# A weight ring of sixteen 1 MB slots in place of eight 2 MB slots, on eight cores

## The chip, the cores and the metric

The kernel runs on one Trainium2 chip, on all 8 of its cores at once. The cores share nothing but the chip: each computes 32 of the 256 positions, and each reads all weights from memory for itself. The metric is the device time of the slowest core, in microseconds (us).

## The reference

One layer of a hybrid streaming encoder in float32 over 256 positions with a model width of 2048. A convolution group and a state-space group work side by side on one input projection, their results are joined by an output projection, and a gated feed-forward network of width 5632 follows.

```python
h = rmsnorm(x, norm_mix_pre)
proj = h @ w_in                                  # 2048 x 5136
c_a, c_g, z, xbc, dt_raw = split(proj)
u = silu(layernorm(causal_conv31(c_a * sigmoid(c_g))))
xs, bm, cm = split(silu(causal_conv4(xbc)))
y = ssd_chunked(xs, softplus(dt_raw + dt_bias), -exp(a_log), bm, cm) + xs * d
y = grouped_rmsnorm(y * silu(z)) * ssd_norm_w
x = x + rmsnorm(concat(u, y) @ w_out)            # 2048 x 2048
h = rmsnorm(x, norm_ffn_pre)
f = (silu(h @ w_gate) * (h @ w_up)) @ w_down     # 2 of 2048 x 5632, 5632 x 2048
x = x + rmsnorm(f)
```

## The kernel before

Each core takes a window of 256 positions that ends with its own 32 and is filled up with zeros at the front. It normalises the window, transposes it into `x_t` (lines 712 and 356, 721 for the small dt projection), and then works through the weights in one fixed order. All weights pass once through one ring in on-chip memory.

**The stream.** The list `stream` (from line 238) names every transfer of weights in order. The ring has `SLOTS = 8` slots of `UNIT = 4096` columns of float32 by 128 partitions, so a slot holds 2 MB. A full unit is one transfer of 128 rows of 16 KB, a row for each partition, and lies in memory as one contiguous block. The order is:

- the mix stage, in `MIX_ORDER`: a block unit (two blocks of 128 columns of B or xs) followed by two GLU units, four times over; then two C units, a block unit, four Z units and the last block unit: 6 block, 8 GLU, 2 C and 4 Z units;
- 8 units of `w_out`;
- 48 units of the feed-forward network's gate and up weights in three passes (`PASSES`) of 512, 512 and 384 columns for each of four column tiles. A unit is one chunk of 128 rows of both matrices; in the first two passes it holds 2 MB, in the third 1.5 MB with rows of 12 KB;
- 20 units of `w_down`, then 3 transfers of 1 MB (`w_last`), then 2 of 0.5 MB (`w_end`), so the end of the stream is already cut finer than its middle.

**SyncE** (lines 281 to 288) issues the two halves of the window, the dt weights and then the whole stream. From the ninth unit on it waits, ahead of each transfer, for `multiplied` to reach `n - SLOTS + 1`: unit n is issued once unit n - 8 has been multiplied. Each slot has a semaphore of its own, `unit_loaded[n % SLOTS]`.

**TensorE** waits in `unit(n)` for the semaphore of the slot, multiplies all that the unit holds, and the last matmul adds one to `multiplied`. Products: line 766 for the blocks, 744 for GLU, 754 for C, 821 for Z, 884 (`row_product`) for `w_out` and `w_down`, 942 for gate and up. Between them it runs the transposes and small matmuls of the convolutions and of the state-space part; their places are written out by hand after units of `MIX_ORDER`.

**ScalarE and VectorE** take finished banks. They wait for `multiplied` at the unit that ends a product, and in two places for a semaphore that TensorE raises in the middle of a unit: `first_block` (raised at line 767, awaited at line 373: the first of the two blocks of a unit) and `gate_done` (raised at line 945, awaited at line 472: the gate half of the last chunk of a pass, ahead of the up half). The row norm of the mix output and the turn into `h_t` (lines 447 to 671, 893 and 918) stand between `w_out` and the feed-forward stage, and the final norm with the store behind `w_end`.

## Time and profile before

| | us |
|---|---|
| median of 2 runs | 612.44 |
| lowest and highest of them | 611.56, 613.32 |
| the profiled execution, its own time | 610.13 |
| span of its slowest core (core 4) | 608.4 |
| spans of the other cores | 600.8 to 608.3 |

The span is the time from the first to the last instruction of one core; 1.7 us of the execution's own time lie outside it. The page and the rows below are of core 4 unless they name another. "PE" is TensorE's matmuls, "PEld" its weight loads, "SPq" SyncE's queue of DMA issues, "DMA share" the mean busy share of the core's 16 DMA engines.

### The profile page before, as it was taken

What the parts mean: (1) busy time and instruction counts of PE and PEld (TensorE: products, weight loads), DVE (VectorE), ACT (ScalarE), POOL (GpSimd) and SP (SyncE); (2) the same over time, 40 slices, a digit from 0 to 9 for tenths busy, and PEclk for the clock granted to TensorE, in tenths of its full rate; (3) what the DMA queues carried; (4) which work ended last, traced back from release to release, by engine and by line L of the source; (5) the groups of instructions that cost most, each with busy time, mean ns of one, the idle gap of its engine ahead of it and who ended that gap; (6) DMA issues with size and microseconds to landing.
All of it is one profiled execution on the core that took longest, in us unless ns stands there. A gap on an engine that the chain in (4) does not pass through costs nothing.

```text
span 608.4 us, 5545 instructions; the slowest of 8 cores (600.8 to 608.4 us)
## 1 busy us (share of the span) xinstructions
PE 387.3 (64%) x2541; PEld 171.2 (28%) x2541; DVE 63.5 (10%) x117; ACT 54.2 (9%) x107; POOL 5.5 (1%) x26
## 2 busy tenths in 40 slices
PE   1999999999964646465565555555534655555445
PEld 1758667587611101010010100011100212222122
DVE  0341011475201000000000000000000000000001
ACT  3242011311411100000000000000000100000000
POOL 3000000000000000000000000000000000000000
PEclk9999999999986775756567557676786757667767
DMA  8999999999999999999999999999999999999992
GB/s 241 330 335 331 348 333 339 338 335 323 344 338 340 336 345 336 343 338 336 340 337 338 343 336 338 338 336 342 341 336 346 339 337 343 341 339 333 338 333 96
DMA packets 15583, 200.49 MB, mean 330 GB/s; under 512 B 1732, under 2 KB 2244, under 8 KB 2632
## 3 DMA queue, kind: packets, MB, share of 16 engines
q1 hardware_dynamic: 15120, 199.50, 97.2%
q10 hardware_dynamic: 440, 0.64, 0.5%
q8 instruction: 20, 0.33, 0.2%
q14 instruction: 3, 0.02, 0.0%
HBM read 199.87 MB, written 0.26 MB: 329 GB/s over the span
## 4 chain that ended last, share of the span: by engine, by line
DMA 68%; PE 29%; ACT 1%; DVE 1%; issue 0%; DVEq 0%; SPq 0%
DMA ring<-in_w_ffn 35%; DMA ring<-in_w_down 22%; PE ps L766 14%; DMA ring<-in_w_out 5%; PE ps L744 5%; DMA ring<-in_w_end 4%; PE ps L942 3%; PE ps L884 2%; DMA x_rows<-in_x_win 2%; PE ps L821 1%; PE ps L754 1%; PE ps L789 1%; ACT x_t L356 0%; ACT xs_t L345 0%; PE ps L721 0%
## 5 line engine op out<-in xcount | busy, mean ns | idle before, releaser
L942 PE MATMUL ps<-ring,h_t 128*32 128x512 f32 (+1 forms) x768 | 142.6, 886 | 123.9 <-DMA ring<-in_w_ffn 123.1
L884 PE MATMUL ps<-ring,hid_t 128*32 128x256 f32 x704 | 71.9, 578 | 62.6 <-DMA ring<-in_w_down 60.5
L942 PEld LDWEIGHTS ps<-ring,h_t 128*32 128x32 f32 x768 | 26.5, 143 | 236.7 <-DMA ring<-in_w_ffn 184.6
L766 PE MATMUL ps<-x_t,ring 128*128 128x256 f32 x384 | 84.8, 381 | 0.0
L766 PEld LDWEIGHTS ps<-x_t,ring 128*128 128x128 f32 x384 | 72.4, 190 | 12.0 <-issue 2.5
L884 PEld LDWEIGHTS ps<-ring,hid_t 128*32 128x32 f32 x704 | 30.2, 155 | 104.7 <-DMA ring<-in_w_down 53.9
L681 DVE TENSOR_TENSOR hidden<-ps,silu_gate 128x512 f32<-128x512 f32 (+1 forms) x3 | 1.9, 647 | 266.2 <-PE ps L942 266.2
L744 PE MATMUL ps<-ring,x_t 128*64 128x512 f32 x128 | 28.3, 595 | 0.0
L475 ACT ACTIVATE silu_gate<-ps 128x512 f32<-128x512 f32 (+1 forms) x3 | 1.7, 561 | 239.3 <-PE ps L942 239.3
L884 PE MATMUL ps<-ring,y_t 128*32 128x512 f32 x64 | 11.8, 876 | 10.7 <-DMA ring<-in_w_out 10.7
L572 DVE SCALAR_TENSOR_TENSOR xs_t<-x_pad,par,xs_t 128x256 f32<-128x256 f32 x24 | 11.6, 485 | 47.7 <-ACT x_pad L378 47.1
L688 DVE TENSOR_TENSOR scaled<-ps,post_g 128x256 f32<-128x256 f32 x2 | 0.8, 425 | 134.4 <-ACT sq_work L447 134.4
L447 ACT ACTIVATE sq_work<-ps 128x256 f32<-128x256 f32 (+1 forms) x3 | 1.4, 454 | 148.7 <-PE ps L884 148.7
L712 PE MATMUL ps<-ident,x_rows 128*128 128x128 f32 x32 | 5.8, 356 | 13.7 <-DVE x_rows L493 13.7
L744 PEld LDWEIGHTS ps<-ring,x_t 128*64 128x64 f32 x128 | 8.8, 137 | 17.7 <-issue 17.7
L545 DVE TENSOR_TENSOR taps_prod<-u_near,par 128x992 f32<-128x992 f32 x8 | 9.5, 1190 | 3.5 <-ACT u_near L406 3.3
L549 DVE TENSOR_REDUCE u<-taps_prod 128x32 f32<-128x992 f32 x8 | 9.5, 1186 | 0.3
L712 PEld LDWEIGHTS ps<-ident,x_rows 128*128 128x128 f32 x32 | 5.2, 190 | 14.1 <-issue 13.2
L376 ACT ACTIVATE xs_t<-ps,par 128x256 f32<-128x256 f32 x8 | 4.5, 564 | 46.7 <-PE ps L766 46.7
L821 PE MATMUL ps<-ring,x_t 128*32 128x256 f32 x128 | 7.5, 381 | 0.0
L884 PEld LDWEIGHTS ps<-ring,y_t 128*32 128x32 f32 x64 | 2.2, 134 | 18.8 <-DMA ring<-in_w_out 14.2
L884 PE MATMUL ps<-ring,u 128*32 128x512 f32 x64 | 7.5, 595 | 0.0
(149 smaller groups left out, 144.0 us busy)
## 6 DMA issues: line engine op xcount, KB each, us to landing
ring<-in_w_ffn SPq DMA_DIRECT2D x32, 2048.0 KB, 46.5
ring<-in_w_down SPq DMA_DIRECT2D x20, 2048.0 KB, 46.4
ring<-in_w_ffn SPq DMA_DIRECT2D x16, 1536.0 KB, 35.1
ring<-in_w_glu SPq DMA_DIRECT2D x8, 2048.0 KB, 36.1
ring<-in_w_out SPq DMA_DIRECT2D x8, 2048.0 KB, 32.1
ring<-in_w_blocks SPq DMA_DIRECT2D x6, 2048.0 KB, 31.9
ring<-in_w_z SPq DMA_DIRECT2D x4, 2048.0 KB, 27.9
ring<-in_w_c SPq DMA_DIRECT2D x2, 2048.0 KB, 31.9
```

Source lines behind the costliest of these rows:

```text
L376: act.activation(dst, src, ACT.Identity, bias=pcol("xb", i), scale=pcol("xw", i * TAPS4 + TAPS4 - 1)).then_inc(x_first, 1)
L545: dve.tensor_tensor(taps_prod[:, :, :], windows(u_near[:, b, at:at + 1], [1, OWN], [1, TAPS]), pcol("dw_w", b * TAPS, TAPS).unsqueeze(1).t ...
L549: dve.tensor_reduce(u[:, b, :], taps_prod[:, :, :], AXIS_X, ALU.add).then_inc(conv_done, 1)
L572: dve.scalar_tensor_tensor(dst, x_pad[:, m % 2, k:k + WIN], pcol("xw", i * TAPS4 + k), dst, ALU.mult, ALU.add).then_inc(x_tap, 1)
L712: last = pe.transpose(ps[:, q, i * P:(i + 1) * P], x_rows[:, h, (k0 + i) * P:(k0 + i + 1) * P], ident[:, :])
L744: last = pe.matmul(near_tile(NB * g + b, j), x_t[:, k, WIN - NEAR:WIN], w[:, i, g, b, j, :], start=(k == 0), stop=(k == KC - 1))
L754: last = pe.matmul(near_tile(C_BANK, j)[:, 0:CW], x_t[:, k, WIN - NEAR:WIN], w[:, i, j, :], start=(k == 0), stop=(k == KC - 1))
L766: last = pe.matmul(ps[:, block_bank(m), 0:WIN], w[:, b, k, :], x_t[:, k, :], start=(k == 0), stop=(k == KC - 1))
L789: last = pe.matmul(ps[:, LN_BANK, at:at + OWN], mean_w[:, :], src[:, b, :], start=(b == 0), stop=(b == CB - 1))
L821: last = pe.matmul(tile(Z_BANK, j)[:, 0:GPT * GW], x_t[:, k, WIN - OWN:WIN], w[:, i, j * GPT * GW:(j + 1) * GPT * GW], start=(k == 0), sto ...
L884: last = pe.matmul(tile(bank, j)[:, 0:width], chunk, w[:, i, j, b, :], start=(first and i == 0), stop=(final and i == len(chunks) - 1))
L942: last = pe.matmul(tile(pass_banks(i)[g], j)[:, 0:width], h_t[:, k, :], w[:, q, g, j, :], start=(k == 0), stop=(k == KC - 1))
```

## The change

The ring keeps its size and becomes sixteen slots of 2048 columns (1 MB). Every full unit now comes by two transfers, of the first and of the second half of its columns. The arrays in memory stay as they are, so a transfer takes 8 KB (6 KB in the third pass) out of each row, and the rows lie 16 KB (12 KB) apart. `w_last` and `w_end` keep their size and take a slot each, as before. Each half has a slot and a semaphore of its own, TensorE waits for each half, and each half's last matmul adds one to `multiplied`. SyncE issues half n once half n - 16 is multiplied. The semaphores `first_block` and `gate_done` go: the half's count says the same. The matmuls and their order are the same in every stage. The diff, cut to its core (the other edits put `halves_done(...)` where an index of a unit stood):

```diff
-SLOTS = 8
+HALF = UNIT // 2
+SLOTS = 16
...
-DOWN_PARTS = [(ROW_K, (0, 1))] * DOWN_FULL + [(1, (0, 1))] * DOWN_SINGLE + [(1, (0,)), (1, (1,))]
...
-        ring = keep("ring", [P, SLOTS, UNIT])
+        ring = keep("ring", [P, SLOTS, HALF])
...
-        unit_loaded = [sem(f"unit_loaded{i}") for i in range(SLOTS)]
+        half_loaded = [sem(f"half_loaded{i}") for i in range(SLOTS)]
...
-        first_block = sem("first_block")
...
-        stream = [({"glu": w_glu, "c": w_c, "block": w_blocks, "z": w_z}[kind][n], UNIT) for kind, n in MIX_ORDER]
+        def halves(src, size):
+            return [(src[:, 0:size // 2], size // 2), (src[:, size // 2:size], size // 2)]
+        stream = [part for kind, n in MIX_ORDER
+                  for part in halves({"glu": w_glu, "c": w_c, "block": w_blocks, "z": w_z}[kind][n], UNIT)]
-        stream += [(w_out[n], UNIT) for n in range(OUT_UNITS)]
+        stream += [part for n in range(OUT_UNITS) for part in halves(w_out[n], UNIT)]
-        for w, (_, width), k in zip(w_ffn, PASSES, PASS_K):
+        for w, (_, width) in zip(w_ffn, PASSES):
-            stream += [(w[n], k * 2 * TILES * width) for n in range(KC // k)]
+            stream += [part for k in range(KC) for part in halves(w[k], 2 * TILES * width)]
-        stream += [(w_down[n], UNIT) for n in range(DOWN_FULL)]
+        stream += [part for n in range(DOWN_FULL) for part in halves(w_down[n], UNIT)]
-        stream += [(w_end[half], D // 2) for half in range(2)]
+        stream += [(w_end[part], D // 2) for part in range(2)]
+        def halves_done(kind, n, b=1):
+            return 2 * AT[kind, n] + b + 1
...
-                sp.dma_start(ring[:, n % SLOTS, 0:size], src).then_inc(unit_loaded[n % SLOTS], 16)
+                sp.dma_start(ring[:, n % SLOTS, 0:size], src).then_inc(half_loaded[n % SLOTS], 16)
...
-                if m % 2:
-                    act.wait_ge(multiplied, AT["block", m // 2] + 1)
-                else:
-                    act.wait_ge(first_block, m // 2 + 1)
+                act.wait_ge(multiplied, halves_done("block", m // 2, m % 2))
...
-            def unit(n):
-                pe.wait_ge(unit_loaded[n % SLOTS], 16 * (n // SLOTS) + 16)
+            def half(n):
+                pe.wait_ge(half_loaded[n % SLOTS], 16 * (n // SLOTS) + 16)
...
-                w = unit(AT["glu", n]).rearrange("p (k g b j c) -> p k g b j c", k=GLU_K, g=2, b=NB, j=NT)
-                for i in range(GLU_K):
-                    k = GLU_K * n + i
+                for i in range(2):
+                    k = 2 * n + i
+                    w = half(2 * AT["glu", n] + i).rearrange("p (g b j c) -> p g b j c", g=2, b=NB, j=NT)
-                                last = pe.matmul(near_tile(NB * g + b, j), x_t[:, k, WIN - NEAR:WIN], w[:, i, g, b, j, :],
+                                last = pe.matmul(near_tile(NB * g + b, j), x_t[:, k, WIN - NEAR:WIN], w[:, g, b, j, :],
-                last.then_inc(multiplied, 1)
+                    last.then_inc(multiplied, 1)
-                w = unit(AT["c", n]).rearrange("p (k j c) -> p k j c", k=C_K, j=NT)
-                for i in range(C_K):
-                    k = C_K * n + i
-                    for j in range(NT):
-                        last = pe.matmul(near_tile(C_BANK, j)[:, 0:CW], x_t[:, k, WIN - NEAR:WIN], w[:, i, j, :],
-                                         start=(k == 0), stop=(k == KC - 1))
-                last.then_inc(multiplied, 1)
+                for q in range(2):
+                    w = half(2 * AT["c", n] + q).rearrange("p (k j c) -> p k j c", k=C_K // 2, j=NT)
+                    for i in range(C_K // 2):
+                        k = C_K * n + C_K // 2 * q + i
+                        for j in range(NT):
+                            last = pe.matmul(near_tile(C_BANK, j)[:, 0:CW], x_t[:, k, WIN - NEAR:WIN], w[:, i, j, :],
+                                             start=(k == 0), stop=(k == KC - 1))
+                    last.then_inc(multiplied, 1)
-                w = unit(AT["block", n]).rearrange("p (b k c) -> p b k c", b=2, k=KC)
+                    w = half(2 * AT["block", n] + b).rearrange("p (k c) -> p k c", k=KC)
-                        last = pe.matmul(ps[:, block_bank(m), 0:WIN], w[:, b, k, :], x_t[:, k, :], start=(k == 0), stop=(k == KC - 1))
-                    last.then_inc(multiplied if b else first_block, 1)
+                        last = pe.matmul(ps[:, block_bank(m), 0:WIN], w[:, k, :], x_t[:, k, :], start=(k == 0), stop=(k == KC - 1))
+                    last.then_inc(multiplied, 1)
...
-                w = unit(AT["z", n]).rearrange("p (k c) -> p k c", k=Z_K)
-                for i in range(Z_K):
-                    k = Z_K * n + i
-                    for j in range(TILES):
-                        last = pe.matmul(tile(Z_BANK, j)[:, 0:GPT * GW], x_t[:, k, WIN - OWN:WIN],
-                                         w[:, i, j * GPT * GW:(j + 1) * GPT * GW], start=(k == 0), stop=(k == KC - 1))
-                last.then_inc(multiplied, 1)
+                for q in range(2):
+                    w = half(2 * AT["z", n] + q).rearrange("p (k c) -> p k c", k=Z_K // 2)
+                    for i in range(Z_K // 2):
+                        k = Z_K * n + Z_K // 2 * q + i
+                        for j in range(TILES):
+                            last = pe.matmul(tile(Z_BANK, j)[:, 0:GPT * GW], x_t[:, k, WIN - OWN:WIN],
+                                             w[:, i, j * GPT * GW:(j + 1) * GPT * GW], start=(k == 0), stop=(k == KC - 1))
+                    last.then_inc(multiplied, 1)
...
-            def row_product(n, chunks, banks, width, first, final):
-                w = unit(n)[:, 0:len(chunks) * len(banks) * TILES * width]
-                w = w.rearrange("p (k j b c) -> p k j b c", k=len(chunks), j=TILES, b=len(banks))
-                for i, chunk in enumerate(chunks):
-                    for b, bank in enumerate(banks):
-                        for j in range(TILES):
-                            last = pe.matmul(tile(bank, j)[:, 0:width], chunk, w[:, i, j, b, :], start=(first and i == 0),
-                                             stop=(final and i == len(chunks) - 1))
+            def row_product(n, chunk, banks, width, first, final):
+                w = half(n)[:, 0:len(banks) * TILES * width].rearrange("p (j b c) -> p j b c", j=TILES, b=len(banks))
+                for b, bank in enumerate(banks):
+                    for j in range(TILES):
+                        last = pe.matmul(tile(bank, j)[:, 0:width], chunk, w[:, j, b, :], start=first, stop=final)
...
-                row_product(AT_OUT + n, [u[:, k, :] if k < CB else y_t[:, k - CB, :] for k in range(ROW_K * n, ROW_K * (n + 1))],
-                            [OUT_BANK], RW, n == 0, n == OUT_UNITS - 1)
+                for k in (2 * n, 2 * n + 1):
+                    row_product(AT_OUT + k, u[:, k, :] if k < CB else y_t[:, k - CB, :], [OUT_BANK], RW, k == 0, k == KC - 1)
...
-            for i, ((_, width), ku) in enumerate(zip(PASSES, PASS_K)):
+            for i, (_, width) in enumerate(PASSES):
-                for n in range(KC // ku):
-                    w = unit(AT_FFN[i] + n)[:, 0:ku * 2 * TILES * width].rearrange("p (k g j c) -> p k g j c", k=ku, g=2, j=TILES)
-                    for q in range(ku):
-                        k = ku * n + q
-                        for g in range(2):
-                            for j in range(TILES):
-                                last = pe.matmul(tile(pass_banks(i)[g], j)[:, 0:width], h_t[:, k, :], w[:, q, g, j, :],
-                                                 start=(k == 0), stop=(k == KC - 1))
-                            if k == KC - 1 and g == 0:
-                                last.then_inc(gate_done, 1)
-                    last.then_inc(multiplied, 1)
-                    if i and n == 1:
+                for k in range(KC):
+                    for g in range(2):
+                        w = half(AT_FFN[i] + 2 * k + g)[:, 0:TILES * width].rearrange("p (j c) -> p j c", j=TILES)
+                        for j in range(TILES):
+                            last = pe.matmul(tile(pass_banks(i)[g], j)[:, 0:width], h_t[:, k, :], w[:, j, :],
+                                             start=(k == 0), stop=(k == KC - 1))
+                        last.then_inc(multiplied, 1)
+                    if i and k == 1:
-            last_chunks = PASSES[-1][1] // P * TILES
-            k = 0
-            for n, (chunks, halves) in enumerate(DOWN_PARTS):
-                if n == 1:
+            early = len(DOWN_ORDER) - PASSES[-1][1] // P * TILES
+            for k, chunk in enumerate(DOWN_ORDER):
+                if k == 2:
-                ready = len(PASSES) if k + chunks > len(DOWN_ORDER) - last_chunks else len(PASSES) - 1
-                if n == 0 or ready == len(PASSES):
-                    pe.wait_ge(hid_ready, ready)
-                row_product(AT_DOWN + n, [hid_t[:, c, :] for c in DOWN_ORDER[k:k + chunks]],
-                            [DOWN_BANKS[half] for half in halves], RW // 2, n == 0,
-                            k + chunks == len(DOWN_ORDER))
-                if halves[-1] == 1:
-                    k += chunks
+                if k == 0:
+                    pe.wait_ge(hid_ready, len(PASSES) - 1)
+                if k == early:
+                    pe.wait_ge(hid_ready, len(PASSES))
+                if k < len(DOWN_ORDER) - 1:
+                    row_product(AT_DOWN + k, hid_t[:, chunk, :], DOWN_BANKS, RW // 2, k == 0, False)
+                else:
+                    for part in range(2):
+                        row_product(AT_DOWN + k + part, hid_t[:, chunk, :], [DOWN_BANKS[part]], RW // 2, False, True)
```

## Rows read from the trace of the kernel before

**Rows 1.** The page: span, rates in 40 slices, the DMA queue's packets, MB, share.
```profile
span 608.4 us, 5545 instructions; the slowest of 8 cores (600.8 to 608.4 us)
...
GB/s 241 330 335 331 348 333 339 338 335 323 344 338 340 336 345 336 343 338 336 340 337 338 343 336 338 338 336 342 341 336 346 339 337 343 341 339 333 338 333 96
...
q1 hardware_dynamic: 15120, 199.50, 97.2%
```

**Rows 2.** Windows of core 4 by stage: busy us of each engine, granted clock, DMA share, GB/s.
```profile
22.00:162.00 140.00, 140.00 (x800) 99.38 (x796) 48.03 (x87) 32.12 (x60) 0.00 (x0) 1.00 1.00 336
162.00:197.00 35.00, 21.03 (x200) 5.88 (x192) 4.43 (x10) 4.55 (x12) 0.00 (x0) 0.83 1.00 341
...
205.00:434.00 229.00, 125.69 (x648) 23.16 (x640) 1.38 (x2) 2.39 (x4) 0.00 (x0) 0.64 1.00 339
```

**Rows 3.** The page: the chain of waits that ended last, by engine.
```profile
DMA 68%; PE 29%; ACT 1%; DVE 1%; issue 0%; DVEq 0%; SPq 0%
```

**Rows 4.** Timeline of TensorE, two neighbouring gate and up units; in brackets the idle time before.
```profile
227.61 3.64 PE L942 MATMUL ps<-ring,h_t 128*32 128x512 f32 x16 [2.61 <-DMA ring<-in_w_ffn]
233.81 3.64 PE L942 MATMUL ps<-ring,h_t 128*32 128x512 f32 x16 [2.56 <-DMA ring<-in_w_ffn]
```

**Rows 5.** The page's DMA issues, full units: median us from issue to landing.
```profile
ring<-in_w_ffn SPq DMA_DIRECT2D x32, 2048.0 KB, 46.5
ring<-in_w_down SPq DMA_DIRECT2D x20, 2048.0 KB, 46.4
ring<-in_w_ffn SPq DMA_DIRECT2D x16, 1536.0 KB, 35.1
...
ring<-in_w_z SPq DMA_DIRECT2D x4, 2048.0 KB, 27.9
```

**Rows 6.** Windows of core 4, then of core 6: 2 MB, then 1.5 MB transfers.
```profile
210.00:385.00 175.00, 95.23 (x452) 16.42 (x444) 0.69 (x1) 1.19 (x2) 0.00 (x0) 0.63 1.00 338
400.00:440.00 40.00, 21.02 (x148) 5.12 (x148) 0.00 (x0) 0.60 (x1) 0.00 (x0) 0.71 1.00 340
...
210.00:385.00 175.00, 94.15 (x456) 16.55 (x460) 0.69 (x1) 1.19 (x2) 0.00 (x0) 0.61 1.00 341
400.00:440.00 40.00, 19.04 (x128) 4.29 (x128) 0.00 (x0) 0.00 (x0) 0.00 (x0) 0.71 1.00 343
```

**Rows 7.** Windows of core 4 at the start, then at the end of the stream.
```profile
0.00:10.00 10.00, 0.00 (x0) 0.00 (x0) 0.00 (x0) 2.23 (x3) 4.07 (x24) 1.00 0.77 190
10.00:13.00 3.00, 0.00 (x0) 0.00 (x0) 1.35 (x2) 1.55 (x3) 0.00 (x0) 1.00 1.02 314
...
595.00:598.00 3.00, 3.00 (x33) 1.42 (x25) 0.00 (x0) 0.00 (x0) 0.00 (x0) 0.50 0.37 154
598.00:600.00 2.00, 1.15 (x20) 0.51 (x16) 0.00 (x0) 0.00 (x0) 0.00 (x0) 0.99 0.13 53
600.00:602.00 2.00, 1.35 (x24) 0.68 (x24) 0.00 (x0) 0.00 (x0) 0.00 (x0) 1.00 0.08 31
```

**Rows 8.** All issues of the ring: ns each, minimum/median/maximum; time to landing.
```profile
L286 SPq DMA_DIRECT2D ring<-in_w_ffn x48: 327/328/328, 163.5 to 430.9; - x48
...
L286 SPq DMA_DIRECT2D ring<-in_w_blocks x6: 327/464/1606, 2.2 to 111.5; - x6
...
DMA to landing us min/median/max: 18.5/42.1/56.9
```

**Rows 9.** Timeline of TensorE across units of the mix stage, and at its end.
```profile
104.33 7.09 PE L744 MATMUL ps<-ring,x_t 128*64 128x512 f32 x32
111.24 3.62 PE L754 MATMUL ps<-ring,x_t 128*64 128x256 f32 x32
...
172.34 1.92 PE L884 MATMUL ps<-ring,y_t 128*32 128x512 f32 x16 [0.61 <-DMA ring<-in_w_out]
```

**Rows 10.** Timeline of TensorE behind the last full units, on to the last matmuls.
```profile
593.07 6.08 PE L884 MATMUL ps<-ring,hid_t 128*32 128x256 f32 x64 [4.76 <-DMA ring<-in_w_down]
...
602.95 0.64 PE L884 MATMUL ps<-ring,hid_t 128*32 128x256 f32 x8 [0.59 <-DMA ring<-in_w_end]
```

More of the change, by code:

```diff
@@ L226, in build @@
         x_new, h_scaled, h_turned, h_ready = sem("x_new"), sem("h_scaled"), sem("h_turned"), sem("h_ready")
-        gate_done, gate_silu, hid_made = sem("gate_done"), sem("gate_silu"), sem("hid_made")
+        gate_silu, hid_made = sem("gate_silu"), sem("hid_made")
         hid_turned, hid_ready, out_made = sem("hid_turned"), sem("hid_ready"), sem("out_made")
@@ L400, in _ @@
                 conv_block_act(m)
-            act.wait_ge(multiplied, AT["glu", GLU_UNITS - 1] + 1)
+            act.wait_ge(multiplied, halves_done("glu", GLU_UNITS - 1))
             act.activation(gate_buf[:, :], ps[:, NB:2 * NB, :].rearrange("p b n -> p (b n)"), ACT.Sigmoid).then_inc(gate_sig, 1)
@@ L407, in _ @@
                            ps[:, GLUT_BANK, :].rearrange("p (c j t) -> p c j t", j=NT, t=NEAR), ACT.Copy).then_inc(near_taken, 1)
-            act.wait_ge(multiplied, AT["c", C_UNITS - 1] + 1)
+            act.wait_ge(multiplied, halves_done("c", C_UNITS - 1))
             act.activation(c_row[:, :], ps[:, C_BANK, 0:CW], ACT.Copy).then_inc(c_taken, 1)
@@ L420, in _ @@
             xs_take(2)
-            act.wait_ge(multiplied, AT["z", Z_UNITS - 1] + 1)
+            act.wait_ge(multiplied, halves_done("z", Z_UNITS - 1))
             act.activation(z_silu[:, :], ps[:, Z_BANK, 0:GPT * GW], ACT.Silu).then_inc(z_act, 1)
@@ L471, in _ @@
             for i, (_, width) in enumerate(PASSES):
-                act.wait_ge(gate_done, i + 1)
+                act.wait_ge(multiplied, AT_FFN[i] + 2 * KC - 1)
                 if i >= 2:
```

## The prediction, written before the changed kernel ran

> **What bounds the kernel now.** I read the page's head and its rates first, then windows by stage, the chain of waits, TensorE's timeline, and last the DMA issues with their time to landing. The page shows the DMA queue with packets in flight for 97.2% of the span and a rate that, from the second slice to the last but one, stays between 323 and 348 GB/s whatever the engines do [rows 1]. The windows say it stage by stage: in the mix stage TensorE is busy for all 140 of 140 us, in the feed-forward stage for 126 of 229, and the DMA share is 1.00 and the rate 336 to 341 GB/s in both [rows 2]. The chain of waits puts 68% on DMA and 29% on PE [rows 3]. The 29% mislead: in the mix stage TensorE is full, but the transfers behind it never stop for it, so the stream of 199.5 MB is the longer of the two from end to end. At TensorE's timeline one sees the stream as a metronome: a unit every 6.20 us (227.61 to 233.81), of which 3.64 are matmuls and 2.56 are waiting for the next landing [rows 4]; 2.097 MB in 6.20 us is 338 GB/s.
>
> A sum for the profiled execution: 1.9 MB have come by 10 us (10 us at 190 GB/s [rows 7]); the other 197.6 MB at 338 GB/s take 585 us and end at 595. From 595 to 602 the engines run out one after another, at shares of 0.37, 0.13 and 0.08 [rows 7]. The last eight matmul records begin at 602.95 [rows 10] and 5.4 us of sum, root, scaling and store lead to 608.4 [rows 1]; with 1.7 us outside the span that is the execution's 610.1. The median of the runs is 612.4, which is 2.3 more; I work out changes on the first and add them to the second.
>
> **The change part by part.** It moves no byte less, so it can act in four ways only: on the rate of the 585 us, on whether the queue ever empties, on the start, and on the end.
>
> *Waits of TensorE.* A unit's first half can be multiplied when it has landed, some 3.1 us before the second. In the feed-forward stage one stall of 2.6 us per unit [rows 4] becomes two of about 1.3. That removes nothing from the path: what is late next is the second half, at the same moment as the unit now. At the lower clock a half costs 3.64 / 2 = 1.82 us, which is under the 3.1 us between landings, so a lower clock from shorter bursts is hidden too; without that cover, above 3.1 us for a half, TensorE would set the pace. In the mix stage there are 20 units and so 20 waits more on a TensorE that is never idle. Between a GLU and a C unit, across a wait for a landed slot, the timeline shows no idle time (104.33 + 7.09 ends after 111.24 [rows 9]), so 0; at the most, a tenth of a us each, 2 us of TensorE. Behind such a wait stand the matmuls alone, and whoever waits for these banks. The 2 us would be swallowed before 172.34, where TensorE has already stood idle 0.61 us for a weight [rows 9]: at most 1.4 us reach anything, and the stream does not feel them, as the next part shows. 0 us, bounds 0 and +1.4.
>
> *Release of slots and the depth of the queue.* A transfer lands 46.5 us after its issue in the feed-forward stage [rows 5]: at 338 GB/s that is 15.7 MB in flight out of 16.8 MB of ring. The shortest landing in the whole kernel is 18.5 us [rows 8], 6.2 MB. So the queue has never been nearer to empty than three units, even while the mix stage's TensorE holds slots. Returning a slot after 1 MB and not after 2 adds about half a MB in flight on average to a queue that isn't short of it: 0 us.
>
> *SyncE's issues.* 80 units of 2 MB and 16 of 1.5 MB become 192 transfers, 96 more. An issue takes 0.328 us when the queue runs, up to 1.606 at the start [rows 8]. One 1 MB half drains in 3.1 us, so even the dearest issue is twice as quick as the drain; filling sixteen slots at that price takes 26 us, and the bytes in them 50. 0 us; what it costs if it isn't hidden is a rival below.
>
> *The rate with smaller transfers and cut rows.* This is the uncertain term. Each row of 16 KB is now read as two pieces of 8 KB in two transfers, with a gap of 8 KB between neighbours. No weight transfer of before reads cut rows, so I bound it. The nearest rows are the third pass's transfers of 1.5 MB with rows of 12 KB: they run at 340 GB/s where 2 MB ones ran at 338 on core 4, and at 343 against 341 on core 6 [rows 6]. Per MB that is 0.64 transfers against 0.48, a step of 0.16; the change makes it 0.95, a step three times as long. If the step to 1.5 MB had cost 1 GB/s (I allow that much against the +2 seen, for single slices differ by more), three would cost 3 GB/s, 0.9% of 585, +5 us; if the +2 were real, three steps would be +6 GB/s, -10 us. Far ends: the load of the window at the start, which has rows of 8 KB, shows 314 GB/s from 10 to 13 us [rows 7], with the ramp of the queue in it: 585 x 338 / 314 = 630, +45 us. The best slice of the page, 348 GB/s [rows 1], would give 568, -17 us. I take the value of the nearest rows, no difference: 0 us.
>
> The Trainium skill ("DMA: Bandwidth & Descriptors", the section on the anatomy of one DMA) gives a transfer from GpSimd's queue a fixed cost of about 2.0 us beside its bytes. Charged one behind the other to 96 more transfers this would be an estimated 192 us. The equal rates of 1.5 and 2 MB transfers [rows 6] speak against charging it so, where transfers stand queued.
>
> *Start and end.* The first unit's landing isn't what starts the products: the window's load, norm and transposes are, and these transfers stand ahead of the ring's in SyncE's queue, unchanged. 0 us. At the end `w_last` and `w_end` keep their sizes. The last full unit comes in halves, but the matmuls from 593.07 on run for 6.08 us through landed weights [rows 10] and the last `w_end` is awaited afterwards all the same. 0 us.
>
> Sum: 0 on 610.1, so 612.4 on the median; I say 612.5. Adding the small bounds, this case by itself reaches from 607 to 618.
>
> **The rivals.**
>
> *Cut rows slow the stream (slower).* One mechanism: every engine reads 8 KB pieces 16 KB apart, memory serves that worse than whole rows, and the rate falls in all 585 us. For it: the only 8 KB rows seen run at 314 GB/s [rows 7], and the stream is all that counts, so each per cent costs 5.9 us. Against it: 12 KB rows cost nothing [rows 6]. It decides from 331 GB/s on, where 585 becomes 597.4 and the loss passes 2% (12.2 us). Halfway between 338 and 314, at 326, it is +22 us: 634.
>
> *Each transfer has a gap that nothing hides (slower).* If the 0.328 us of an issue [rows 8] passed from transfer to transfer with engines idle, 96 x 0.328 = 31 us, 644. Against it stand a DMA share of 1.00 [rows 2] and the 1.5 MB rates: 16 units with a third more transfers per MB would show 1.8% less rate (0.328 us more often by 0.16 per MB, 0.338 MB a us: 0.328 x 0.16 x 0.338 = 0.018), and show none.
>
> *The ends of the engines draw together (within 2%).* From 595 to 602 some 5.5 us of the sixteen engines' time are lost to engines that are through early (0.63 x 3 + 0.87 x 2 + 0.92 x 2 [rows 7]). If finer slots kept the engines closer, up to 5.5 us would go: 607. Against it: the lead of a fast engine is limited by the ring's bytes, and these stay.
>
> *The stream quickens (faster).* If shorter bursts on the sixteen engines and finer refill let the stream hold its best slice of 348 GB/s [rows 1], -17 us: 595. For it speaks the +2 GB/s of the third pass; against it that the rate is the same at full and at three-quarter depth, so something outside the ring sets it. The Trainium skill ("HBM Reference", specifications) gives a core of a pair that streams together about 358 GB/s as its share of the memory; the 338 seen lie 6% under that, and by it the stream would end an estimated 33 us earlier at the best.
>
> *The change doesn't do what it says (within 2%).* SyncE's queue may not take sixteen transfers at once. Then landings would come some 23 us after the issue and not 46. That is 8 MB in flight, more than the 6.2 MB with which the mix stage runs at 336 [rows 2, 8]; 612 to 616.
>
> **How the numbers follow.** No change 0.70, cut rows 0.12, gap per transfer 0.03, ends together 0.05, quicker stream 0.05, shallow queue 0.05. So faster by over 2% has 0.05, within 2% 0.80, slower 0.15; 2% is about what a measurement of this kernel can tell from no change. The range takes in the no-change case, the ends' rival and the milder part of the cut rows, up to a rate loss of 2%: 604 to 624.
>
> **What would show it.** Right: a DMA share of 1.00 and 336 to 341 GB/s in the windows of rows 2 and 6, some 192 issues of 1024 and 768 KB, landing after about 46 us in the feed-forward stage, TensorE waiting twice per unit for about half as long, the busy TensorE of 22 to 162 unmoved, and the tail behind 595 as it is. Wrong: a rate under 332 with the share still at 1.00 (cut rows), a share under 0.97 (gaps or an empty queue), a rate over 345 (quicker), or issues of SyncE well over 0.33 us each in mid-stream (a shallow queue).

## The result

The changed kernel takes 616.44 us (median of 22 runs, 613.52 to 623.25), the kernel before 613.22 us (21 runs, 610.68 to 623.89). In some executions the cores of one die (0 to 3, or 4 to 7) run longer at a lower granted clock; the ratio of the others, which all ratios below are of too, is 1.0065, 95% interval 1.0037 to 1.0093: slower by some 4 us, clear of no change and far under 2%. The profiled execution took 614.43 us against 610.13.

The page of the changed kernel first, to be read beside [rows 1]:

```profile
span 612.7 us, 5638 instructions; the slowest of 8 cores (608.5 to 612.7 us)
...
GB/s 235 338 339 335 338 336 331 336 343 337 335 334 337 337 331 343 340 342 339 342 335 334 338 335 340 324 333 333 331 329 346 342 341 336 337 323 341 345 318 81
...
q1 hardware_dynamic: 28944, 199.50, 96.7%
```

The bytes are the same and the packets nearly double, 15120 to 28944: most packets are a row of one partition. Between the 26th and the 30th number, the third pass's stretch, the rate lies at 324 to 333 where before it was 336 to 342. The windows of the slowest core (core 6; columns as in [rows 2]) answer to [rows 2, 6, 7]:

```profile
22.00:162.00 140.00, 140.00 (x800) 99.49 (x796) 48.03 (x87) 31.88 (x60) 0.00 (x0) 1.00 1.00 337
...
210.00:385.00 175.00, 105.64 (x452) 11.84 (x452) 0.69 (x1) 1.19 (x2) 0.00 (x0) 0.52 1.00 338
400.00:440.00 40.00, 23.67 (x132) 3.86 (x132) 0.00 (x0) 0.60 (x1) 0.00 (x0) 0.59 0.99 332
460.00:560.00 100.00, 62.35 (x495) 18.36 (x499) 0.56 (x1) 2.46 (x4) 0.00 (x0) 0.52 1.00 338
...
595.00:598.00 3.00, 1.36 (x16) 0.60 (x16) 0.00 (x0) 0.00 (x0) 0.00 (x0) 0.50 0.75 253
```

TensorE is full in the mix stage as before, and the engines are busy as before; what they carry in a us is a little less. Since single cores scatter, I take the mean of the eight cores' windows: 337.5 to 336.4 GB/s from 30 to 160 us, 339.6 to 338.0 from 210 to 385, 341.1 to 330.9 from 400 to 440, 340.6 to 337.5 from 470 to 560. Over stages of about 140, 197, 75 and 123 us these losses of 0.3, 0.5, 3.0 and 0.9% are 0.5, 0.9, 2.2 and 1.1 us, in all 4.7; the two profiled executions differ by 4.3. So the time went into the stream's rate, and nearly half of it into the third pass, an eighth of the stream.

Two more things changed that cost nothing visible. TensorE's timeline, beside [rows 4]:

```profile
229.69 1.94 PE L944 MATMUL ps<-ring,h_t 128*32 128x512 f32 x8 [1.66 <-DMA ring<-in_w_ffn]
232.60 1.94 PE L944 MATMUL ps<-ring,h_t 128*32 128x512 f32 x8 [0.97 <-DMA ring<-in_w_ffn]
235.53 1.93 PE L944 MATMUL ps<-ring,h_t 128*32 128x512 f32 x8 [0.99 <-DMA ring<-in_w_ffn]
```

A step every 2.9 to 3.6 us, 1.9 of it busy: each stall has become two short ones, and the granted clock of the stretch has gone from 0.63 [rows 6] to 0.52, nearly all of it at 1.2 GHz. And SyncE's issues, beside [rows 5, 8]:

```profile
ring<-in_w_ffn SPq DMA_DIRECT2D x64, 1024.0 KB, 34.3
ring<-in_w_down SPq DMA_DIRECT2D x40, 1024.0 KB, 33.2
ring<-in_w_ffn SPq DMA_DIRECT2D x32, 768.0 KB, 28.0
...
L294 SPq DMA_DIRECT2D ring<-in_w_ffn x96: 449/2460/8532, 162.9 to 445.6; - x96
...
DMA to landing us min/median/max: 15.5/32.9/38.8
```

An issue takes 2.46 us in the median and not 0.328, and a half lands 34 us after it and not 46. The queue does not take sixteen transfers: SyncE stands inside an issue until an older row has left. At 338 GB/s some 10.7 to 11.6 MB are in flight (34.3 us, with or without the 2.5 of the issue), where 15.7 were.

### The profile page after: what moved, and what is told of

The parts are those of the page before. It is cut to its first block, busy times and chain, and to the rows that moved or that the text cites. A ratio compares the mean times of both kernels' runs of the same rounds, so it can differ in the third digit from the quotient of the medians.

```text
span 612.7 us, 5638 instructions; the slowest of 8 cores (608.5 to 612.7 us)
## 1 busy us (share of the span) xinstructions
PE 420.3 (69%) x2541; PEld 160.0 (26%) x2541; DVE 63.5 (10%) x117; ACT 54.2 (9%) x107; POOL 5.5 (1%) x26
## 3 DMA queue, kind: packets, MB, share of 16 engines
q1 hardware_dynamic: 28944, 199.50, 96.7%
## 4 chain that ended last, share of the span: by engine, by line
DMA 75%; PE 22%; ACT 1%; SPq 0%; DVE 0%; issue 0%; DVEq 0%
DMA ring<-in_w_ffn 47%; DMA ring<-in_w_down 16%; PE ps L772 11%; DMA ring<-in_w_last 5%; DMA ring<-in_w_out 5%; PE ps L749 5%; DMA x_rows<-in_x_win 2%; PE ps L828 1%; PE ps L760 1%; PE ps L944 1%; PE ps L889 1%; SPq L294 0%; ACT x_t L364 0%; ACT xs_t L353 0%; PE ps L726 0%; PE ps L847 0%
## 5 line engine op out<-in xcount | busy, mean ns | idle before, releaser
L944 PE MATMUL ps<-ring,h_t 128*32 128x512 f32 (+1 forms) x768 | 163.5, 946 | 107.8 <-DMA ring<-in_w_ffn 107.0
L889 PE MATMUL ps<-ring,hid_t 128*32 128x256 f32 x704 | 83.4, 624 | 50.1 <-DMA ring<-in_w_down 47.3
L944 PEld LDWEIGHTS ps<-ring,h_t 128*32 128x32 f32 x768 | 19.4, 138 | 248.7 <-DMA ring<-in_w_ffn 242.1
L889 PEld LDWEIGHTS ps<-ring,hid_t 128*32 128x32 f32 x704 | 26.2, 157 | 107.5 <-DMA ring<-in_w_down 77.2
L577 DVE SCALAR_TENSOR_TENSOR xs_t<-x_pad,par,xs_t 128x256 f32<-128x256 f32 x24 | 11.6, 485 | 47.7 <-ACT x_pad L383 47.1
L717 PEld LDWEIGHTS ps<-ident,x_rows 128*128 128x128 f32 x32 | 5.0, 182 | 14.4 <-issue 13.0
L760 PE MATMUL ps<-ring,x_t 128*64 128x256 f32 x64 | 7.3, 381 | 0.0
## 6 DMA issues: line engine op xcount, KB each, us to landing
ring<-in_w_ffn SPq DMA_DIRECT2D x64, 1024.0 KB, 34.3
```

Of the source, the lines that this page charges most:

```text
L577: dve.scalar_tensor_tensor(dst, x_pad[:, m % 2, k:k + WIN], pcol("xw", i * TAPS4 + k), dst, ALU.mult, ALU.add).then_inc(x_tap, 1)
L717: last = pe.transpose(ps[:, q, i * P:(i + 1) * P], x_rows[:, h, (k0 + i) * P:(k0 + i + 1) * P], ident[:, :])
L760: last = pe.matmul(near_tile(C_BANK, j)[:, 0:CW], x_t[:, k, WIN - NEAR:WIN], w[:, i, j, :], start=(k == 0), stop=(k == KC - 1))
L889: last = pe.matmul(tile(bank, j)[:, 0:width], chunk, w[:, j, b, :], start=first, stop=final)
L944: last = pe.matmul(tile(pass_banks(i)[g], j)[:, 0:width], h_t[:, k, :], w[:, j, :], start=(k == 0), stop=(k == KC - 1))
```

## The experiments

Four differences could carry the 4 us: the rows (twice as many, half as long), the gaps between them in memory, the number of transfers, the shallower queue; and beside them TensorE's clock. After the ratio of the slowest cores' times I give a second one that is steadier, called "middle core": for each run the median of its eight cores' spans, then the ratio of the medians over the same runs, with a 95% interval from resampling them. The slowest of eight cores scatters more than the middle one does. Chips differ by more than the effect: the middle core of the kernel before took 606.9 us on the chip of experiments 1 to 4, 599.8 on that of 5 to 7 and 600.0 to 600.3 on that of 8 to 11. So each ratio is taken on one chip, and rates are best compared within one.

**1. The transfers alone.** Two column halves for each unit, on the unit's one semaphore, in the kernel before:

```diff
+            step = size // 2 if size > D else size
+            return [(ring[:, n % SLOTS, at:at + step], src[:, at:at + step]) for at in range(0, size, step)]
...
-                sp.dma_start(ring[:, n % SLOTS, 0:size], src).then_inc(unit_loaded[n % SLOTS], 16)
+                for dst, part in parts_of(n):
+                    sp.dma_start(dst, part).then_inc(unit_loaded[n % SLOTS], 16)
...
-                pe.wait_ge(unit_loaded[n % SLOTS], 16 * (n // SLOTS) + 16)
+                pe.wait_ge(unit_loaded[n % SLOTS], need[n])
```

`parts_of(n)` lists the transfers of unit n, and `need[n]` counts 16 for each of them in the slot so far. Experiments 2, 6, 7, 9 and 10 change `parts_of` alone.

> The kernel before with 8 slots of 2 MB and its own multiply steps, but each full unit comes by two transfers of half its columns that count onto the unit's one semaphore. Theory 1 (the transfers cost): SyncE's issues rise from 0.33 us to some 2.5 us in mid-stream as in the changed kernel, the third pass runs at 330 to 333 GB/s and w_down at 338, and the time is 2 to 3 us above before (ratio 1.004). Theory 2 (TensorE's shorter bursts and their lower clock cost): time as before, the granted clock back at about 0.755, and any slow issues cost nothing.

Ratio 1.0073 (1.0017 to 1.0128); by the middle core 1.0099 (1.0069 to 1.0110), more than the 1.004 expected. Its issues on core 6 (on cores 0, 2 and 5 the medians are 2.47 to 2.58 us):

```profile
L296 SPq DMA_DIRECT2D ring<-in_w_ffn x96: 327/2362/8658, 194.7 to 456.3; - x96
L296 SPq DMA_DIRECT2D ring<-in_w_down x40: 455/2674/8413, 458.1 to 575.6; - x40
```

The slow issues are back, the third pass runs at 333 GB/s in the mean of the cores and the first passes at 336.5, while TensorE works in whole units. The whole loss is there without the ring's new slots and steps: theory 1, that the transfers cost.

**2. Halves by partition.** As the first, but `ring[at:at + 64]` from `src[at:at + 64, :]`, two transfers of 64 partitions.

> As the first, but a unit is split by partitions: two transfers of 64 rows of the full 16 KB (12 KB). If the queue holds a number of transfers, issues rise to about 2.5 us here too and landing falls to 34 us; if it holds a number of rows, the issues stay at 0.33 us and landing at 46 us. If short rows are what slows the third pass, its window is back at 340 GB/s and the time is that of before within 0.3%; if the number of transfers is, it stays at 332.

Ratio 1.4754 (1.4591 to 1.4917), which neither theory had. Its page:

```profile
GB/s 215 217 217 216 216 217 217 217 216 216 217 218 218 218 217 217 218 218 215 218 220 220 218 218 219 217 227 225 229 226 228 219 220 221 221 220 220 223 221 216
...
q1 hardware_dynamic: 16656, 199.50, 99.4%
```

A flat 217 GB/s with engines busy for 99.4%: each packet is slow. As a test of row length this failed, since something larger came in; experiment 9 repeats it without that. On the queue it does answer: the issues take 0.47 us in the median and the landing 70.1 us, at 217 GB/s some fourteen transfers of 64 rows in flight that block nothing.

**3. Contiguous halves.** The changed kernel, its weights laid out so that a half is one block:

```diff
-            return [(src[:, 0:size // 2], size // 2), (src[:, size // 2:size], size // 2)]
+            return [(src[0], size // 2), (src[1], size // 2)]
...
+        shared[name] = v.reshape(v.shape[0], P, 2, v.shape[2] // 2).transpose(0, 2, 1, 3)
```

> The changed kernel with each half laid out as a block of its own, so that its rows of 8 KB (6 KB) follow one another in memory without gaps. If cut rows slow the stream, the third pass returns to 340 GB/s and the time falls by 2 to 4 us to that of before; if not, 330 to 333 GB/s stay and the ratio stays at 1.003 to 1.0065.

Ratio 1.0063 (1.0025 to 1.0101), middle core 1.0104 (1.0073 to 1.0117). The window of the third pass:

```profile
400.00:440.00 40.00, 25.97 (x140) 3.94 (x132) 0.00 (x0) 0.60 (x1) 0.00 (x0) 0.50 1.00 332
```

The gaps between the rows are not it.

**4. Both halves awaited.** The changed kernel with TensorE in whole units again:

```diff
-                pe.wait_ge(half_loaded[n % SLOTS], 16 * (n // SLOTS) + 16)
+                for m in ((n, n + 1) if n % 2 == 0 and n < AT_DOWN + 2 * DOWN_FULL else (n,)):
+                    pe.wait_ge(half_loaded[m % SLOTS], 16 * (m // SLOTS) + 16)
```

> The changed kernel, but TensorE waits for both halves of a unit ahead of the first matmul and multiplies them back to back; slots, transfers and counts stay. Theory 2: the granted clock returns from 0.67 to about 0.755 and the time falls to that of before. Theory 1: the clock returns, the last matmuls behind the stream are 1 to 2 us shorter at most, and the rates of the windows (338, 332 in the third pass) stay.

Ratio 1.0038 (1.0004 to 1.0073), middle core 1.0102 (1.0071 to 1.0117).

```profile
210.00:385.00 175.00, 94.35 (x452) 19.11 (x452) 0.69 (x1) 1.19 (x2) 0.00 (x0) 0.62 1.00 335
400.00:440.00 40.00, 20.14 (x139) 5.29 (x132) 0.00 (x0) 0.60 (x1) 0.00 (x0) 0.67 0.99 332
```

The clock of the stretch is back at 0.62, the rates stay low, and the middle core is as late as in experiment 3 on the same chip. So neither the clock nor the smaller steps cost anything that shows there, and theory 2 falls. By the slowest core 4 lies 1.5 us under 3; the intervals overlap, and the 1 to 2 us that theory 1 left to the last matmuls would fit.

**5. A shallower queue of full rows.** `SLOTS = 6` in the kernel before.

> The kernel before with six slots of 2 MB, transfers and steps untouched: some 11.5 MB in flight (5.5 transfers, landing after 34 us), as in the changed kernel, but by full rows of 16 KB. Theory 1a (the shallower queue costs): the rates fall to those of the changed kernel (338 in the first passes, 331 to 334 in the third) and the time is 2 to 4 us over before. Theory 1b (twice the rows cost): rates of 340 and 341 GB/s stay and the time is that of before within 0.2%.

Ratio 1.0055 (1.0013 to 1.0098), middle core 1.0031 (1.0017 to 1.0040).

```profile
ring<-in_w_ffn SPq DMA_DIRECT2D x32, 2048.0 KB, 33.9
...
30.00:160.00 130.00, 130.00 (x744) 91.34 (x743) 45.97 (x82) 29.67 (x56) 0.00 (x0) 1.00 0.98 327
...
400.00:440.00 40.00, 20.95 (x145) 4.97 (x141) 0.00 (x0) 0.60 (x1) 0.00 (x0) 0.67 1.01 348
```

Landing after 34 us as in the changed kernel, and the stages behind the mix run at 341, 346 and 342 GB/s in the mean: a queue of that depth (11.6 MB, though only some 700 rows) doesn't slow the stream. What six slots cost lies in the mix stage, where TensorE holds slots long and the share of the engines falls to 0.98. Neither of the two expectations was right in full; for the rates it was 1b. The changed kernel has no such hole in its mix stage (share 1.00).

**6. Quarters.** As the first, with `size // 4`.

> As the first experiment, but four transfers of a quarter of the columns for each full unit: rows of 4 KB (3 KB), four times as many. Theory 1a and a queue that holds about 1400 rows: some 5.7 MB in flight, landing after 17 us, SyncE's issues 1.2 us in mid-stream, and windows with a DMA share well under 1 (330 GB/s or less, 320 in the third pass), time over before by 10 us or more. Theory 1b: the loss grows with the number of rows, from 0.5% at 8 KB to 1 to 1.5% at 4 KB (+6 to +9 us), with the DMA share at 1.00.

Ratio 1.0381 (1.0330 to 1.0431), middle core 1.0381 (1.0359 to 1.0396), that is +23 us.

```profile
ring<-in_w_ffn SPq DMA_DIRECT2D x128, 512.0 KB, 13.0
...
L296 SPq DMA_DIRECT2D ring<-in_w_ffn x192: 432/1060/4832, 186.0 to 466.8; - x192
...
30.00:160.00 130.00, 124.09 (x689) 84.08 (x689) 44.34 (x78) 26.78 (x51) 0.00 (x0) 0.97 1.00 321
210.00:385.00 175.00, 94.66 (x466) 17.80 (x470) 2.03 (x4) 2.74 (x4) 0.00 (x0) 0.66 1.01 334
```

With 13 us of queue the DMA share is still 1.00, so engines without work aren't what slows it. For that 1b is right; its 6 to 9 us are far too low, and 1a, whose share falls, had the time right (10 us or more) and the landing wrong (17 us). What 4 to 5 MB in flight cost besides the rows isn't separated here; in the mix stage TensorE now waits for them (124 busy us of 130).

**7. The third pass alone.** As the first, with `AT_FFN[2] <= n < AT_DOWN` in place of `size > D`.

> The kernel before with two transfers for each of the sixteen 1.5 MB units of the third pass, all other transfers whole. If the third pass's loss (331 to 333 GB/s against 341) comes from its rows of 6 KB, the window 400 to 440 shows it here too and the time is 1 to 2 us over before; if it comes from a state of the queue that all the stream before it builds up, the window stays at 340 GB/s.

Ratio 1.0022 (1.0001 to 1.0044), middle core 1.0036 (1.0020 to 1.0044). Mean rates 342.1 in the first passes and 339.3 in the third, where the kernel before has 339.6 and 341.1 (in its profile, whose chip isn't on record). The third pass falls as the rows of 6 KB would have it, and the time is 1.3 us over before by the slowest core and 2.2 by the middle one, where 1 to 2 were expected. But the third pass is 0.8% under the first passes here and 2.1% under in the changed kernel (331 to 338), and the edit doubles rows and transfers together; experiment 9 takes them apart.

**8. One transfer, two rows.** The kernel before with its whole transfers, each partition's 16 KB coming from two blocks of memory:

```diff
-                sp.dma_start(ring[:, n % SLOTS, 0:size], src).then_inc(unit_loaded[n % SLOTS], 16)
+                dst = ring[:, n % SLOTS, 0:size]
+                if size > D:
+                    dst, src = dst.rearrange("p (h c) -> p h c", h=2), src.rearrange("h p c -> p h c")
+                sp.dma_start(dst, src).then_inc(unit_loaded[n % SLOTS], 16)
...
+        shared[name] = v.reshape(v.shape[0], P, 2, v.shape[2] // 2).transpose(0, 2, 1, 3)
```

> The kernel before with its transfers of 2 MB (1.5 MB), one for a unit, but every partition's 16 KB come as two rows of 8 KB from two blocks of memory: twice the rows, no transfer more. If the number and length of rows cost, this is 0.5 to 0.9% over before, the third pass under its first passes by 1% or more, and SyncE's issues rise above 0.33 us in mid-stream at a landing of some 34 us. If the number of transfers costs, time and rates are those of before and the issues stay at 0.33 us.

Ratio 1.0103 (1.0066 to 1.0141), middle core 1.0083 (1.0069 to 1.0091).

```profile
ring<-in_w_ffn SPq DMA_DIRECT2D x32, 2048.0 KB, 40.9
...
L289 SPq DMA_DIRECT2D ring<-in_w_ffn x48: 368/5513/13677, 162.9 to 431.2; - x48
```

No transfer more, and the loss and the slow issues are both there. One line of the expectation fails: the third pass, expected 1% or more under the first passes, lies 0.3% under them (337.8 against 338.9).

A full queue goes with twice the rows in most of this kernel, so it could be the queue that costs. The trace has a stretch without it: the transfers that land between 115 and 190 us were issued almost all at 0.368 us. The window of core 4, and below it that of experiment 9's core 3 on the same chip, with full rows:

```profile
L289 SPq DMA_DIRECT2D ring<-in_w_out x8: 367/368/3843, 114.4 to 161.1; - x8
L289 SPq DMA_DIRECT2D ring<-in_w_z x4: 368/368/368, 86.4 to 107.5; - x4
...
115.00:190.00 75.00, 63.89 (x540) 42.10 (x542) 32.29 (x46) 16.25 (x31) 0.00 (x0) 0.96 0.99 338
115.00:190.00 75.00, 65.48 (x546) 42.07 (x542) 32.27 (x46) 15.87 (x31) 0.00 (x0) 0.93 1.00 343
```

In the mean of the eight cores these are 338.0 (337 to 339) and 341.2 GB/s (340 to 343), 0.9% apart as later on: the loss is there before the queue fills.

**9. Twice the transfers, no row more.** Even and odd partitions:

```diff
+            if size <= D:
+                return [(ring[:, n % SLOTS, 0:size], src)]
+            return [(ring[at:P:2, n % SLOTS, 0:size], src[at:P:2, :]) for at in range(2)]
```

> The kernel before with two transfers for a unit, one of the 64 even and one of the 64 odd partitions, full rows of 16 KB (12 KB): twice the transfers, no row more, and each transfer lies across all partitions. If the second experiment's 217 GB/s came from each transfer staying in one half of the partitions, the rate is back at 335 to 340 here; if from 64 rows in a transfer as such, it is 217 again. Given the first: with theory 1b the time is that of before within 0.2% and issues stay under 0.5 us; if transfers cost, it is 0.5% over.

Ratio 1.0016 (0.9978 to 1.0054), middle core 1.0003 (0.9990 to 1.0013).

```profile
ring<-in_w_ffn SPq DMA_DIRECT2D x64, 1024.0 KB, 42.1
...
L297 SPq DMA_DIRECT2D ring<-in_w_ffn x96: 471/527/1169, 162.6 to 426.6; - x96
...
210.00:385.00 175.00, 94.53 (x452) 16.42 (x452) 0.69 (x1) 1.20 (x2) 0.00 (x0) 0.62 1.00 341
```

Over the whole kernel 96 transfers more cost nothing that shows. For the first passes 8 and 9 settle it between rows and transfers: on the same chip they ran at 338.9 and 341.9 GB/s, 0.9% apart. The third pass is another matter: here it runs at 339.0 GB/s in the mean (336 to 343), 0.8% under the first passes, with no row more. So the 0.8% of experiment 7 can't be put down to its rows. 0.8% of 75 us is 0.6 us, which the interval of the whole kernel has room for. The landings also say what the queue counts. Here 42.1 us at 342 GB/s are 14.4 MB, fourteen transfers of 1 MB in flight without a slow issue (0.53 us in the median, hardly above the 0.5 expected); in the changed kernel about eleven of the same size block it. Fourteen of 64 rows are some 880 rows, eleven of 128 are 1400. So it is rows that fill it, somewhere above 1000.

**10. Uneven parts.** As the seventh, but two transfers of 2048 and of 1024 columns.

> The kernel before, only the third pass's 1.5 MB units by two transfers, of 2048 and of 1024 columns (rows of 8 and of 4 KB) in place of two of 6 KB as in the seventh experiment. If the number of rows sets the loss, the third pass lies 1 to 2% under the first passes here as there (339 against 342); if a row of 6 KB is bad in itself, the third pass rises to the first passes' rate or above.

Ratio 1.0002 (0.9960 to 1.0043), middle core 1.0016 (1.0005 to 1.0033). Mean rates 342.8 in the first passes and 339.4 in the third, 1.0% under: a row of 6 KB isn't bad in itself. As in the seventh, rows and transfers double together.

**11. Longer rows.** The kernel before, with 60 of its units by 30 transfers of 4 MB into two slots:

```diff
-                    sp.wait_ge(multiplied, n - SLOTS + 1)
...
+                    sp.wait_ge(multiplied, n - SLOTS + (2 if size == 2 * UNIT else 1))
+                if size == 2 * UNIT:
+                    dst = ring[:, n % SLOTS:n % SLOTS + 2, :].rearrange("p s c -> p (s c)")
...
+        shared[name] = v.reshape(v.shape[0] // 2, 2, P, UNIT).transpose(0, 2, 1, 3).reshape(v.shape[0] // 2, P, 2 * UNIT)
```

> The other direction: the kernel before, but w_out, the first two passes and w_down (60 of its units, 126 of 199.5 MB) come by 30 transfers of 4 MB into two neighbouring slots, with rows of 32 KB. If every row has a price of its own, which the step from 16 to 8 KB put at 0.8 to 0.9% of the stream, then half as many rows bring 0.45% of 126 / 338 = 373 us, 1.7 us (ratio 0.997), and the windows of these stages rise by 1 to 2 GB/s. If the rate at 16 KB has reached what something else allows, rates and time stay as before; coarser release can then only cost.

602.13 us against 604.58 on its chip in the median, ratio 0.9928 (0.9886 to 0.9970), middle core 0.9977 (0.9970 to 0.9988), -1.4 us.

```profile
q1 hardware_dynamic: 10800, 199.50, 97.6%
...
ring<-in_w_ffn SPq DMA_DIRECT2D x16, 4096.0 KB, 43.4
...
L308 SPq DMA_DIRECT2D ring<-in_w_ffn x32: 327/328/328, 166.8 to 425.9; - x32
```

The one version that beats both kernels, by a little: 10800 packets, issues at 0.328 us again, and about the time that the row's price had forecast. But the second half of that forecast, rates 1 to 2 GB/s higher in the stages with the longer rows, can't be seen. These run at 341.6 GB/s (210 to 385 us) and 342.6 (470 to 560), where rows of 16 KB on the same chip gave 341.9 and 342.8, and 344.0 and 342.8 (9, 10). The third pass, whose transfers this experiment leaves alone, runs at 343.6, and the transfers, slots and multiply steps have changed too. So where the 1.4 us were won is open, and that fewer rows won them isn't shown.

**The price of a row.** Each engine carries a sixteenth of the rows. The change gives it (80 + 16) x 128 / 16 = 768 rows more; experiment 8, with the same rows, costs the middle core 4.9 us (604.93 against 599.98): 6.4 ns a row. Experiment 1 costs 6.0 us (612.90 against 606.90): 7.8 ns. Experiment 6 adds 2304 for 22.8 us: 9.9 ns, with the thin queue of its mix stage in it; by its rate in the first passes alone (332.9 against 342.1 in the seventh, same chip: 2.8% of the 776 ns that 16 KB take at a sixteenth of 338 GB/s, over three rows) 7 ns. Experiment 9 adds none and costs none. Two do not fit one price. Experiments 7 and 10 add 128 rows each, in the third pass, for 2.2 and 1.0 us: 17 and 8 ns, with the 16 transfers more in them. Experiment 11 takes 60 x 128 / 16 / 2 = 240 rows away for 1.4 us, which would be 5.7 ns, without the higher rates that this needs; its agreement may be chance. So 6 to 8 ns is the step from 16 to 8 KB, shown by 1 and 8; beyond it the price is an extrapolation.

The Trainium skill ("DMA: Bandwidth & Descriptors", the section on why small descriptors are slow) puts a fixed overhead of about 3 bus cycles on each packet of the engine, at 32 bytes a cycle. For rows of 8 KB against 16 KB that is an estimated 3/256 - 3/512 = 0.6%, for 4 KB 1.8%. The measured 0.8 to 0.9% and 2.8% agree in kind and come out half as large again.

## Why the prediction was right, and where it was not

*The bound.* The stream sets the time: shown, but for a us or two. The kernels with cut rows moved with its rate, and halving TensorE's steps or raising its clock again (4) moved nothing in the middle core.

*Waits of TensorE, 0 us.* Right. The stalls split as said, 1.94 us of work (1.82 forecast) in some 3.1, and the lower clock was hidden.

*Release and depth, 0 us.* The time was right and the working wrong. The half MB more in flight never came: in flight went down by 4 to 5 MB. That nothing follows for the rates was shown by experiment 5.

*SyncE's issues, 0.328 us each.* Wrong in size, 2.46 us, right in effect. I took the price of an issue from a queue that was never full. The case stood among the rivals at 0.05 ("the change doesn't do what it says", 612 to 616, issues well over 0.33 us), and its sign came, though milder: 34 us to the landing and not 23, and, by experiment 5, not itself the cost. One more sign of being wrong came in one stage, a rate under 332 with full engines: 330.9 in the third pass.

*The rate, 0 us, bounds -10 and +5.* This term was mis-sized. It came to about +4.7 us, at the very end of its bounds. The step that failed is the extrapolation from the third pass: I read its +2 GB/s as "rows of 12 KB cost nothing". By 6 ns a row they should cost it 0.3%, 1 GB/s, against 16 KB rows; that stage seems to run a little faster for another reason, which hid the price. Both the 1 GB/s I allowed and the 0.9% made of it were the right figures, and I took no difference instead. Even those were right by luck: they scaled with transfers per MB, which over the whole kernel cost nothing (9), and only because rows rise with them did the figure fit. That 616.44 lies in 604 to 624 is owed to the width of that range and to how small the price is; 612.5 rests on a zero in the one term that wasn't zero.

*Cut rows slow the stream.* Half right as a rival: the rows do slow it, but by their number and not by the gaps (3), and at 338 GB/s in the first passes, far from the 331 where it would have decided; only the third pass came there. The 314 GB/s of the start says nothing on rows of 8 KB, and they weren't the only such rows seen: `w_last` has them too.

*A gap per transfer.* Its 31 us are excluded by experiment 9: 96 transfers more change the middle core by a ratio of 1.0003 (0.9990 to 1.0013); the 0.6 us of the third pass are all that may be left. The Trainium skill ("DMA: Bandwidth & Descriptors", the anatomy of one DMA) gives a transfer from GpSimd's queue a fixed 2.0 us. Charged one behind the other to 96 transfers from SyncE's queue that was an estimated 192 us, and none of it shows in experiment 9.

*Start and end, 0 us.* The window's load, and TensorE's first product, come as before. The tail behind 595 us, expected as it is, came later with the stream. The end too is set by the last engine: the same steps of 2.5 us per transfer of `w_last`, beside [rows 10]:

```profile
601.58 1.07 PE L889 MATMUL ps<-ring,hid_t 128*32 128x256 f32 x16 [0.87 <-DMA ring<-in_w_last]
604.02 3.40 PE L889 MATMUL ps<-ring,hid_t 128*32 128x256 f32 x32 [1.37 <-DMA ring<-in_w_last]
```

Here the last three products stand in one block at the lower clock. If the two `w_end` landed after 1.25 and 2.5 us as before, the block ends (3.40) some 0.25 us later than at the full clock (2.5 + 0.64); I have not tested this.

*What stays open.* Why the third pass loses 2 to 3% in the changed kernel. Rows alone, one transfer for a unit, leave it 0.3% under the first passes (8). Transfers alone, no row cut, leave it 0.8% under (9), with both it is 0.8 and 1.0% (7, 10), and in the kernels that split every unit 1.0, 1.0, 1.3 and 2.1% (1, 3, 4, changed); with neither it lies 0.4 to 1.5% above them (before, 5, 11). So in this stage the number of transfers has a part that the rest of the stream doesn't show. Of its 2.2 us, 128 rows at 6.4 ns are 0.8. What makes it so is unknown, and the window is 40 us with cores that scatter by up to 7 GB/s. Open too is why mix and first passes lost only 0.3 and 0.5% in the changed kernel where experiment 8, against 9, lost 1.2 and 0.9%, and why the spans of the changed kernel's cores lie closer (608.5 to 612.7 against 600.8 to 608.4).

## What to carry to other kernels

When a stream of weights runs at its ceiling, its rows per partition are the price list: here 6 to 8 ns of an engine for each row, so 16 KB rows beat 8 KB rows by 0.8 to 1.0%. A kernel with 32 KB rows was another 0.2% quicker, for a reason not shown. If a slot must come free earlier, the cheapest ways here are to cut the multiply steps and leave the transfers whole, or to cut a transfer into even and odd partitions (ratio 1.0003); a cut along the row cost 0.8 to 1.0%, and one into two blocks of 64 partitions 47%. A cost of issue read from a queue that isn't full says nothing of the queue once it is.

## What the runs showed of the hardware

- Transfers of 64 neighbouring partitions ran at 217 GB/s on the slowest core (221 in the mean of the first passes), of 64 even or odd ones at 342 (2, 9). The Trainium skill ("SBUF — State Buffer", the section on the DMA port swizzle) has partitions 0 to 63 and 64 to 127 on different halves of the 16 ports. Half of the 435 GB/s that the Trainium skill ("DMA: Bandwidth & Descriptors", where 436 GB/s comes from) gives for sixteen ports is an estimated 218, and the trace agrees.
- The queue behind SyncE blocked further issues at between about 1000 and 1500 rows in flight, by no constant number (some 1060 in experiment 6, 1400 in the changed kernel, 1500 in 8); 880 rows in fourteen transfers did not fill it (9). A full queue shows as long issues (2.46, 5.51 and 1.06 us in the changed kernel, 8 and 6), not as idle engines.
- The same amount of TensorE work in bursts of 1.9 us every 3.1 had a granted clock of 0.52, in bursts of twice that length every 6.2 us 0.62 to 0.63.
